# Tanh in place of sigmoid in a two-layer hybrid decoder step on eight cores

## The edit

Each sigmoid becomes a tanh of half its argument, sigmoid(z) = 0.5 (1 + tanh(z/2)). The "+ 1" moves into the VectorE multiplication that follows, which becomes a scalar_tensor_tensor, and the halves are folded into a neighbouring one; in the sample part of mLSTM one VectorE tensor_scalar on 64x64 is added. The scheduler's label of Tanh is that of Silu and Sin; with a penalty of 0 the label does not move anything.

```diff
-_TABSET = {AF.Exp: "e", AF.Ln: "e", AF.Silu: "s", AF.Sin: "s", AF.Sigmoid: "g"}
+_TABSET = {AF.Exp: "e", AF.Ln: "e", AF.Silu: "s", AF.Sin: "s", AF.Sigmoid: "g", AF.Tanh: "s"}
...
@@ ml_phase: output gate, and where it is used
-P.a(... e.activation(out=mo[:, i, :], in_=ps[:, :], func=AF.Sigmoid) ...)
+P.a(... e.activation(out=mo[:, i, :], in_=ps[:, :], func=AF.Tanh, scale=0.5) ...)
...
-P.v(... e.tensor_tensor(out=d0i[:], in0=d0i[:], in1=rt[:], op=ALU.mult) ...)
+P.v(... e.scalar_tensor_tensor(out=d0i[:], in0=d0i[:], scalar=0.5, in1=rt[:], op0=ALU.mult, op1=ALU.mult) ...)
 P.v(... e.tensor_tensor(out=oTi[:], in0=oTi[:], in1=d0i[:], op=ALU.mult) ...)
-P.v(... e.tensor_tensor(out=oTi[:], in0=oTi[:], in1=mo[:, i, :], op=ALU.mult) ...)
+P.v(... e.scalar_tensor_tensor(out=oTi[:], in0=mo[:, i, :], scalar=1.0, in1=oTi[:], op0=ALU.add, op1=ALU.mult) ...)
...
@@ s5_phase: GELU
-P.a(... e.activation(out=g2_, in_=g1, func=AF.Sigmoid, scale=1.5957691) ...)
+P.a(... e.activation(out=g2_, in_=g1, func=AF.Tanh, scale=0.79788456) ...)
-P.v(... e.tensor_tensor(out=usl, in0=g2_, in1=ysl, op=ALU.mult) ...)
+P.v(... e.scalar_tensor_tensor(out=usl, in0=g2_, scalar=1.0, in1=ysl, op0=ALU.add, op1=ALU.mult) ...)
...
@@ s5_phase: GLU (the same in its sample part)
-P.a(... e.activation(out=sgn, in_=ps[...], func=AF.Sigmoid) ...)
+P.a(... e.activation(out=sgn, in_=ps[...], func=AF.Tanh, scale=0.25) ...)
-P.v(... e.tensor_tensor(out=sg_[...], in0=sg_[...], in1=syn, op=ALU.mult) ...)
+P.v(... e.scalar_tensor_tensor(out=sg_[...], in0=sg_[...], scalar=1.0, in1=syn, op0=ALU.add, op1=ALU.mult) ...)
-P.v(... e.tensor_tensor(out=mixp[:, fo_, :], in0=sg_[:], in1=sga, op=ALU.mult) ...)
+P.v(... e.scalar_tensor_tensor(out=mixp[:, fo_, :], in0=sg_[:], scalar=0.25, in1=sga, op0=ALU.mult, op1=ALU.mult) ...)
...
@@ ml_sample
-P.a(... e.activation(out=osn[:, 2, :], in_=og, func=AF.Sigmoid) ...)
+P.a(... e.activation(out=osn[:, 2, :], in_=og, func=AF.Tanh, scale=0.5) ...)
+P.v(... e.tensor_scalar(out=osn[:, 2, :], in0=osn[:, 2, :], scalar1=0.5, scalar2=0.5, op0=ALU.mult, op1=ALU.add) ...)
```

More of the change, by code:

```diff
@@ L797, in ml_phase @@
                 ps = fm_group(wD, 256 + i * 128, blk)
-                P.a(lambda e, ps=ps, i=i: e.activation(out=mo[:, i, :], in_=ps[:, :], func=AF.Sigmoid), r=[ps.tok], w=[mo.tok])
+                P.a(lambda e, ps=ps, i=i: e.activation(out=mo[:, i, :], in_=ps[:, :], func=AF.Tanh, scale=0.5), r=[ps.tok], w=[mo.tok])
             for i in range(2 if KMASK & 16 else 0):
@@ L916, in ml_phase @@
                 P.a(lambda e, d0i=d0i: e.activation(out=d0i[:], in_=d0i[:], func=AF.Exp, scale=-1.0), r=[d0i.tok], w=[d0i.tok])
-                P.v(lambda e, d0i=d0i: e.tensor_tensor(out=d0i[:], in0=d0i[:], in1=rt[:], op=ALU.mult), r=[d0i.tok, rt.tok], w=[d0i.tok])
+                P.v(lambda e, d0i=d0i: e.scalar_tensor_tensor(out=d0i[:], in0=d0i[:], scalar=0.5, in1=rt[:], op0=ALU.mult, op1=ALU.mult), r=[d0i.tok, rt.tok], w=[d0i.tok])
                 P.v(lambda e, d0i=d0i, oTi=oTi: e.tensor_tensor(out=oTi[:], in0=oTi[:], in1=d0i[:], op=ALU.mult), r=[oTi.tok, d0i.tok], w=[oTi.tok])
-                P.v(lambda e, i=i, oTi=oTi: e.tensor_tensor(out=oTi[:], in0=oTi[:], in1=mo[:, i, :], op=ALU.mult), r=[oTi.tok, mo.tok], w=[oTi.tok])
+                P.v(lambda e, i=i, oTi=oTi: e.scalar_tensor_tensor(out=oTi[:], in0=mo[:, i, :], scalar=1.0, in1=oTi[:], op0=ALU.add, op1=ALU.mult), r=[oTi.tok, mo.tok], w=[oTi.tok])
                 head_norm_gate(oTi, mg[:, i, :], mg.tok, gn[:, l * 4 + 2 + i:l * 4 + 2 + i + 1], mixp[:, i, :], ceni, sqi, mixp.tok[i])
@@ L1247, in s5_phase @@
                 P.v(lambda e, ysl=ysl: e.tensor_tensor(out=g1, in0=g1, in1=ysl, op=ALU.mult), r=[t1_t.tok, ya.tok], w=[t1_t.tok])
-                P.a(lambda e: e.activation(out=g2_, in_=g1, func=AF.Sigmoid, scale=1.5957691), r=[t1_t.tok], w=[t2_t.tok])
+                P.a(lambda e: e.activation(out=g2_, in_=g1, func=AF.Tanh, scale=0.79788456), r=[t1_t.tok], w=[t2_t.tok])
                 usl = AP(uT[ft].t, t8 * 256, [[T, 128], [1, 256]])
-                P.v(lambda e, ysl=ysl, usl=usl: e.tensor_tensor(out=usl, in0=g2_, in1=ysl, op=ALU.mult), r=[t2_t.tok, ya.tok], w=[uT[ft].tok])
+                P.v(lambda e, ysl=ysl, usl=usl: e.scalar_tensor_tensor(out=usl, in0=g2_, scalar=1.0, in1=ysl, op0=ALU.add, op1=ALU.mult), r=[t2_t.tok, ya.tok], w=[uT[ft].tok])
         rot[0] = [0, 1, 2, 3, 4, 5]
@@ L1263, in s5_phase @@
                 sgn = AP(sg_.t, 0, [[TB, 128], [1, 8], [8, 64]])
-                P.a(lambda e, ps=ps, sgn=sgn: e.activation(out=sgn, in_=ps[:, :].rearrange("p (s j) -> p s j", s=8), func=AF.Sigmoid), r=[ps.tok], w=[sg_.tok])
+                P.a(lambda e, ps=ps, sgn=sgn: e.activation(out=sgn, in_=ps[:, :].rearrange("p (s j) -> p s j", s=8), func=AF.Tanh, scale=0.25), r=[ps.tok], w=[sg_.tok])
                 syn = AP(uT[fo_].t, blk * 64, [[T, 128], [1, 64], [256, 8]])
-                P.v(lambda e, syn=syn: e.tensor_tensor(out=sg_[:].rearrange("p (j s) -> p j s", s=8), in0=sg_[:].rearrange("p (j s) -> p j s", s=8), in1=syn, op=ALU.mult),
-                    r=[sg_.tok, uT[fo_].tok], w=[sg_.tok])
+                P.v(lambda e, syn=syn: e.scalar_tensor_tensor(out=sg_[:].rearrange("p (j s) -> p j s", s=8), in0=sg_[:].rearrange("p (j s) -> p j s", s=8), scalar=1.0, in1=syn,
+                                                            op0=ALU.add, op1=ALU.mult), r=[sg_.tok, uT[fo_].tok], w=[sg_.tok])
                 sga, sgtok = sgp(fo_, blk)
-                P.v(lambda e, fo_=fo_, sga=sga: e.tensor_tensor(out=mixp[:, fo_, :], in0=sg_[:], in1=sga, op=ALU.mult), r=[sg_.tok, sgtok], w=[mixp.tok[fo_]])
+                P.v(lambda e, fo_=fo_, sga=sga: e.scalar_tensor_tensor(out=mixp[:, fo_, :], in0=sg_[:], scalar=0.25, in1=sga, op0=ALU.mult, op1=ALU.mult),
+                    r=[sg_.tok, sgtok], w=[mixp.tok[fo_]])
             outproj_part(wo, blk)
@@ L1278, in s5_phase @@
             P.v(lambda e: e.tensor_tensor(out=g1, in0=g1, in1=ysf, op=ALU.mult), r=[sst.tok, ysacc.tok], w=[sst.tok])
-            P.a(lambda e: e.activation(out=g2_, in_=g1, func=AF.Sigmoid, scale=1.5957691), r=[sst.tok], w=[sst.tok])
-            P.v(lambda e: e.tensor_tensor(out=ysf, in0=g2_, in1=ysf, op=ALU.mult), r=[sst.tok, ysacc.tok], w=[ysacc.tok])
+            P.a(lambda e: e.activation(out=g2_, in_=g1, func=AF.Tanh, scale=0.79788456), r=[sst.tok], w=[sst.tok])
+            P.v(lambda e: e.scalar_tensor_tensor(out=ysf, in0=g2_, scalar=1.0, in1=ysf, op0=ALU.add, op1=ALU.mult), r=[sst.tok, ysacc.tok], w=[ysacc.tok])
             P.v(lambda e: e.tensor_copy(out=usT[:], in_=ysacc[:]), r=[ysacc.tok], w=[usT.tok])
@@ L1286, in s5_phase @@
                                                                     start=(fi_ == 0), stop=(fi_ == 1)), r=[wglu.tok, usT.tok], w=[ps.tok])
-                P.a(lambda e, ps=ps, fo_=fo_: e.activation(out=sst[:, fo_, :], in_=ps[:, 0:NS], func=AF.Sigmoid), r=[ps.tok], w=[sst.tok])
-                P.v(lambda e, fo_=fo_: e.tensor_tensor(out=sst[:, fo_, :], in0=sst[:, fo_, :], in1=ysacc[:, fo_, :], op=ALU.mult), r=[sst.tok, ysacc.tok], w=[sst.tok])
-                P.v(lambda e, fo_=fo_: e.tensor_tensor(out=mixs[:, fo_, :], in0=sst[:, fo_, :], in1=sgs[:, fo_, :], op=ALU.mult), r=[sst.tok, sgs.tok], w=[mixs.tok])
+                P.a(lambda e, ps=ps, fo_=fo_: e.activation(out=sst[:, fo_, :], in_=ps[:, 0:NS], func=AF.Tanh, scale=0.25), r=[ps.tok], w=[sst.tok])
+                P.v(lambda e, fo_=fo_: e.scalar_tensor_tensor(out=sst[:, fo_, :], in0=sst[:, fo_, :], scalar=1.0, in1=ysacc[:, fo_, :], op0=ALU.add, op1=ALU.mult),
+                    r=[sst.tok, ysacc.tok], w=[sst.tok])
+                P.v(lambda e, fo_=fo_: e.scalar_tensor_tensor(out=mixs[:, fo_, :], in0=sst[:, fo_, :], scalar=0.25, in1=sgs[:, fo_, :], op0=ALU.mult, op1=ALU.mult),
+                    r=[sst.tok, sgs.tok], w=[mixs.tok])
             outproj_s(wo)
@@ L1503, in ml_sample @@
         P.v(lambda e: e.scalar_tensor_tensor(out=Cq, in0=Cq, scalar=ws, in1=osn[:, 2, :], op0=ALU.mult, op1=ALU.add), r=[osn.tok, sm.tok], w=[osn.tok])
-        P.a(lambda e: e.activation(out=osn[:, 2, :], in_=og, func=AF.Sigmoid), r=[qk4.tok], w=[osn.tok])
+        P.a(lambda e: e.activation(out=osn[:, 2, :], in_=og, func=AF.Tanh, scale=0.5), r=[qk4.tok], w=[osn.tok])
+        P.v(lambda e: e.tensor_scalar(out=osn[:, 2, :], in0=osn[:, 2, :], scalar1=0.5, scalar2=0.5, op0=ALU.mult, op1=ALU.add), r=[osn.tok], w=[osn.tok])
         P.v(lambda e: e.scalar_tensor_tensor(out=Cq, in0=Cq, scalar=rc, in1=osn[:, 2, :], op0=ALU.mult, op1=ALU.mult), r=[osn.tok, sm.tok], w=[osn.tok])
```

## The program it belongs to

```python
hn = _rms_norm(x, norm_w);  proj = einsum('btd,de->bte', hn, w_in)
# mLSTM
mh, c, n, m = _mlstm(q, k, v, ig, log_sigmoid(m_f + b_f), c0, n0, m0)
mh = mh * sigmoid(m_o)
ml_out = _head_norm(mh, ml_gn) * silu(m_g)
# S5
sy, s5re, s5im = _s5(...)
sy = gelu(sy)
sy = sy * sigmoid(einsum('btc,ce->bte', sy, s5_w_glu))
s5_out = sy * silu(s_g)
# all groups
y = x + einsum('bte,ed->btd', concat([ret_out, ml_out, s5_out, xa_out]), w_out)
```

## Where the time went without the edit

| | before |
|---|---|
| time, median of 2 runs | 2505.22 us (2502.18 to 2508.26) |
| the profiled execution's own time | 2509.15 us |
| its span on the slowest core (core 2) | 2507.6 us |
| PE / DVE / ACT busy | 1462.9 / 1318.3 / 775.3 us |
| ACT_TABLE_LOAD | 133, 170.6 us |
| chain that ended last | PE 42%, DVE 23%, issue 17%, ACT 13% |
| spans of the 8 cores | 2483.2 to 2507.6 us |
| granted TensorE clock | 0.707 to 0.723 of full speed |

### Profiler output for the unedited kernel

How to read it: one execution, slowest core, us unless ns; L and a number is a source line. 1 busy time by engine, 2 the same in 40 slices (tenths; PEclk the granted TensorE clock), 3 DMA queues, 4 the chain that set the end, 5 groups by cost and what they waited for, 6 DMA issues and landing times.

```text
span 2507.6 us, 24488 instructions; the slowest of 8 cores (2483.2 to 2507.6 us)
## 1 busy us (share of the span) xinstructions
PE 1462.9 (58%) x6516; PEld 662.7 (26%) x6516; DVE 1318.3 (53%) x3104; ACT 775.3 (31%) x1275; POOL 115.1 (5%) x91
## 2 busy tenths in 40 slices
PE   0478846656642677654366884664665476765444
PEld 0133312222211223333222331222222122433311
DVE  0665563353454237387567666345346525538756
ACT  0622214333330431322342221433333242132224
POOL 1100000000000000021001000000000000001101
PEclk9877756657756787776678886675775677667666
DMA  9100030000004103100211003000002302200004
GB/s 193 33 1 1 14 64 9 0 1 1 1 11 54 22 25 90 25 1 3 38 25 19 1 14 64 9 0 1 0 1 18 60 9 61 67 9 1 3 1 135
DMA packets 63079, 67.86 MB, mean 27 GB/s; under 512 B 9992, under 2 KB 49112, under 8 KB 62944
## 3 DMA queue, kind: packets, MB, share of 16 engines
q0 software_dynamic: 24800, 25.46, 7.2%
q1 hardware_dynamic: 38144, 40.84, 6.2%
HBM read 73.28 MB, written 14.27 MB: 35 GB/s over the span
## 4 chain that ended last, share of the span: by engine, by line
PE 42%; DVE 23%; issue 17%; ACT 13%; SPq 2%; DMA 2%; DVEq 1%; ACTq 0%
PE ps L214 42%; DVE s_F L214 13%; ACT s_F L214 5%; ACT L214 3%; SPq L214 2%; ACT s_P L214 1%; DVE s_mixp L214 1%; DVE s_xT L214 1%; DVE s_hnT L214 1%; DVE s_Cmlb L214 1%; ACT s_sq L214 1%; DVE s_osn L214 1%; DVEq L303 1%; DMA o_smlm<-s_sm 1%; DVE s_wch L214 1%
## 5 line engine op out<-in xcount | busy, mean ns | idle before, releaser
L214 PE MATMUL ps<-s_hnT,s_wch 128*128 128x512 bf16 (+1 forms) x1728 | 538.0, 432 | 118.3 <-DMA s_wch<-w_in 32.4
L214 PEld LDWEIGHTS ps<-s_hnT,s_wch 128*128 128x128 bf16 (+1 forms) x1728 | 183.0, 110 | 379.6 <-issue 290.9
L214 ACT ACT_TABLE_LOAD x133 | 170.6, 1283 | 341.4 <-PE ps L214 91.9
L214 PE MATMUL ps<-s_mixp,s_wop 128*128 128x512 bf16 x512 | 188.4, 516 | 141.6 <-DVE s_mixp L214 139.2
L214 DVE TENSOR_TENSOR s_xT<-s_xT,ps 128x512 f32<-128x512 f32 x256 | 175.8, 687 | 123.6 <-PE ps L214 114.5
L214 ACT ACTIVATE s_F<-ps 128x512 f32<-128x512 f32 (+3 forms) x197 | 114.5, 599 | 331.7 <-PE ps L214 273.5
L214 ACT ACTIVATE s_F<-s_F 128x512 f32<-128x512 f32 (+2 forms) x279 | 155.0, 563 | 200.1 <-DVE s_F L214 181.2
L214 DVE TENSOR_TENSOR s_F<-s_F 128x512 f32<-128x512 f32 (+1 forms) x288 | 163.2, 577 | 97.1 <-ACT s_F L214 49.7
L214 DVE TENSOR_TENSOR s_F<-ps,s_F 128x512 f32<-128x512 f32 (+1 forms) x176 | 100.6, 612 | 139.5 <-ACT s_F L214 74.7
L214 DVE TENSOR_SCALAR s_F<-s_F 128x256 int32<-128x256 f32 (+3 forms) x96 | 37.7, 393 | 210.4 <-ACT s_F L214 207.6
L214 ACT ACTIVATE s_P<-ps 128x512 bf16<-128x512 f32 (+1 forms) x102 | 60.4, 592 | 218.2 <-PE ps L214 216.5
(11 more groups left out here) (248 smaller groups left out, 2310.1 us busy)
## 6 DMA issues: line engine op xcount, KB each, us to landing
s_wch<-w_in POOLq DMA_DIRECT2D x12, 1024.0 KB, 13.4
s_xT<-xT SPq DMA_DIRECT2D x4, 2048.0 KB, 41.2
s_F<-cv SPq DMA_DIRECT2D x32, 256.0 KB, 2.7
s_F<-ck SPq DMA_DIRECT2D x32, 256.0 KB, 2.8
s_wop<-w_out POOLq DMA_DIRECT2D x8, 512.0 KB, 5.6
o_yT<-s_F SPq DMA_DIRECT2D x16, 256.0 KB, 3.3
o_yT<-s_F POOLq DMA_DIRECT2D x16, 256.0 KB, 4.5
s_F<-sret SPq DMA_DIRECT2D x16, 128.0 KB, 3.0
```

The costliest lines, as they stand in the source:

```text
L214: o = Op(eng, (lambda e, name=name, a_=a_, kw_=kw_: getattr(e, name)(*a_, **kw_)), deps, idx, dma)
```

## Timing with the edit

The edit saved 1.1% of the run time.

| | before | after |
|---|---|---|
| time, median | 2506.79 us (12 runs) | 2480.14 us (13 runs) |
| ratio to before, 95% interval | | 0.9894 (0.9864 to 0.9924) |
| the profiled execution's own time | 2509.15 us | 2473.87 us |
| its span on the slowest core | 2507.6 us (core 2) | 2472.3 us (core 6) |
| ACT_TABLE_LOAD | 133, 170.6 us | 108, 138.6 us |

The kernel is 1.06% faster, about 26.6 us of 2507 (19 to 34 us by the interval). Some runs of either kernel had one die at a lower clock throughout; the medians include them, the ratio leaves them out.

A forecast was written before the change was run, and what follows sets the result against it. The prediction took a serial chain between TensorE, VectorE and ScalarE as the bound in mLSTM and S5. Its 8 + 8 + 2 = 18 loads, about 23 us, less a third left about 15 us: 2489 us, within 2468 to 2508.

The forecast's parts named there:

- VectorE pays nothing: VectorE multiplications: the fused form was expected to take 684 ns against 687 ns for the plain one.
- One load goes per block, 8 in both layers: mLSTM blocks: only the load between a sigmoid and a SiLU goes; loads bordering on exponentials stay.
- a branch with one chance in three: mLSTM blocks: tanh also runs from the exponential's table, one further load per block goes, 10 us, near 2480 us.
- the sum without it: mLSTM and S5: 18 loads, about 23 us, less a third, about 15 us gained, 2489 us.
- I take off a third: All 18 loads: some are hidden or given back at the next TensorE wait, so 23 us become about 15 us.
- its 18 loads: 8 in mLSTM blocks, 8 in S5, 2 in mLSTM's sample parts; about 23 us of ScalarE.
- eight loads there: S5: four loads per layer between sines and sigmoids go, two of those shown lying on the chain.
- the slower ending: Whole kernel: the added operation shifts the scheduler's order, or busier TensorE gets less clock; about 2515 us.

## Review

### Why the prediction was right, and where its sum was not

The main cause is shown: the time went with ScalarE's waiting for 25 table loads, and nearly all of it in the mLSTM blocks. With Sigmoid put back as the function in the changed kernel, and nothing else touched, the 25 loads and the whole time came back (2508.53 us, 0.999 of before, against 0.9894 for the change). With short copies in place of the 16 mLSTM loads, and no load added, it came back as well (2508.37 us, 0.9994).

- **Right: direction and size.** A gain under 2% was forecast, 2489 us within 2468 to 2508; the change gave 0.9894 of before, 2480.14 us. The forecast gain was 16 us and the measured one 26.6, so the range held although three terms of the sum were off, as the points below show.
- **Right: VectorE pays nothing.** The fused forms take 682 to 693 ns, the plain one 688 ns, and with the loads put back the fused forms left no difference to the kernel before.
- **Failed: "the other loads of the block border on exponentials and stay ... One load goes per block, 8 in both layers".** Two went per block. The eviction of the second gate as tanh is served by the same table as the exponentials behind it, so their load went as well: 16 loads in mLSTM, not 8. With Sigmoid put back in that gate alone the count was 116 in place of 108, and six block periods (from the 8-row gate eviction of one mLSTM block to that of the next) took 553.9 in place of 547.5 us, about 1.7 us of it through TensorE's clock. The prediction had this as a branch with one chance in three, 10 us more and 2480 us. It is what came, so the branch deserved more weight than the sum without it. That its 2480 us met the time this closely is in part luck: it priced mLSTM too low and S5 too high, as the next two points show. The Trainium skill, "ScalarE: Activation LUTs", section "Table sets: the hidden batching unit", lists tanh with exp, and the trace agrees: the load between the second gate and the exponentials has no counterpart after. That the loads are placed by the longest run, as the Trainium skill says in "ScalarE activation tables: per-element evaluation and per-set limits", section "Table sets in the compiler and the runtime", fits too: the first gate shares the SiLU's load, the second the exponentials'.
- **Mis-sized: "I take off a third".** The prediction reduced the 23 us of its 18 loads to 15 us, as if some were given back. All 25 loads make 32.1 us and the gain is 26.6 us, but the parts behave in opposite ways. In mLSTM nothing was given back: the six block periods shrank by 19.4 us for 11 loads of 14.1 us. Most of the difference is TensorE's clock: ScalarE's wait for TensorE ahead of that eviction, about 6.2 us with the clock partly at 1.2 GHz, became one of 4.8 us in 21 of 64 blocks, 21 x 1.4 / 8 = 3.7 us a core. With tanh in mLSTM alone the kernel took 2483.31 us, 0.9887 (0.9839 to 0.9935).
- **Mis-sized: S5.** The prediction counted eight loads there at two thirds of their time, about 7 us. Seven went, and the stretches that hold them became 2.6 us shorter with the whole change and 3.7 us with tanh in S5 alone, for 9.0 us of loads. The last two of the first layer's four lay on the chain of waits and gave 2 of their 2.6 us. The two before them, one of them on the chain too, gave nothing: their stretch took 74.8 us before and after, with a granted clock of TensorE of 0.73 before and 0.68 after. The kernel's time is too coarse to show this: with tanh in S5 alone the gain was 8 us (1 to 15), and with the mLSTM waits put back into the full change, S5's loads and two more together were worth 7 us at most. Why the clock falls there was not isolated.
- **Did not happen: the slower ending.** It rested on a shifted order or a lower clock. ScalarE's order is the same in both kernels. The mean granted clock was 0.720 to 0.723 before and 0.718 to 0.725 after on cores 4 to 7. On cores 0 to 3 it was lower before (0.707 to 0.715, after 0.724 to 0.726), but the kernel with the loads put back had 0.719 to 0.727 there and the time of before, so that difference isn't where the gain came from. A lower clock took some of the gain back only in places, as in S5.

### What to carry to other kernels

Before counting the loads that a change of function saves, go through the order of the ScalarE's functions and ask for each border which set could serve both sides; a function that lies in several sets can save a load at borders nobody aimed at. Price a load by what waits directly behind it: here an eviction that TensorE needed back paid it in full, and the chain of waits alone did not tell that from a place where it is given back. A load in mLSTM that paid stood in the chain with 0.07 us and the rest as issue; one of two loads in S5 that gave nothing stood in it with its whole 1.28 us. Where a kernel's waits decide in which stretch TensorE loses its clock, compare the granted clock of the same matmuls in both traces before putting the rest of a gain down to the change.

### What the runs showed of the hardware

- A table load cost its 1283 ns and no more: copies that held ScalarE 1.36 us in the places of the 16 mLSTM loads gave the whole time back (0.9994). The Trainium skill, "ScalarE: Activation LUTs", section "What ACT_TABLE_LOAD costs", adds a drain of about 1380 ns, 2.66 us a switch. Here, in the kernel before, the load at 587.76 us began 0.02 us after the activation before it had ended (587.06 + 0.68 us) and the next activation began 1.29 us later, so no drain is seen and the measurement decides.
- The granted clock of the same 20 matmuls was 0.77 on average in one block before and 1.00 in its counterpart after, although TensorE had idled 1.53 us ahead of them in both and the work ahead ran at 1.00 in both. The number of long waits for these matmuls went with the loads or the copies in their place: 27, 20, 28 and 26 of 64 in the four kernels that had both in a block (the kernel before, the change with Sigmoid as its function, with tanh in S5 alone, with copies for loads), 16 in the one that had one of them (Sigmoid in the second gate), 6 and 11 in the two that had neither (the full change, tanh in mLSTM alone). What in the wait decides it was not isolated.
- In the second layer's first block period one load less gave nothing (89.8 us before, 90.0 us after). On the two cores where its long wait stayed away it was 88.6 us: one load's worth gained, and elsewhere lost again to the lower clock.
- Two loads less in S5 went with a lower granted clock and no gain. The stretch of the first layer that holds them ran at 0.73 on 23 of the 24 cores of the three kernels with Sigmoid in S5 (0.67 on the other) and at 0.68 on all 32 cores of the four with tanh there. It took 74.8 us before and after.
